# Batched weighted values, ordered opening loads, a three-piece output end and aligned buffers in a hybrid trunk kernel

### What is the reference?

```python
u = rms_norm(h, g_mix[i]) @ w_in[i]
c_b, c_c, c_x, p_in, q, k, v = jnp.split(u, SPLITS, axis=-1)
y_conv = c_b * causal_dwconv(c_c * c_x, w_conv[i])
y_pool = multiscale_pool(p_in, w_pool[i], pool_scale[i])
y_attn = stick_breaking_attention(to_heads(q), to_heads(k), to_heads(v))
...
h = h + jnp.concatenate([y_conv, y_pool, y_attn], axis=-1) @ w_out[i]
m = rms_norm(h, g_mlp[i]) @ w_up[i]
h = h + jnp.square(jax.nn.relu(m)) @ w_down[i]
return rms_norm(h, g_final)[:, N_META:]
...
# stick_breaking_attention, per query block
log_keep = jnp.where(mask, jax.nn.log_sigmoid(-z), 0.0)
between = lax.cumsum(log_keep, axis=3, reverse=True) - log_keep
a = jnp.where(mask, jnp.exp(jax.nn.log_sigmoid(z) + between), 0.0)
outs.append(jnp.einsum("bhqk,bhkd->bhqd", a, v[:, :, :end]))
```

### Which lines change?

The weighted values are computed at four places (after the suffix sums of slots 3, 7 and 11, and at the end) for three or four tiles each, in place of one tile a slot; the weights have five buffers in place of two. In the opening, tile 1 of x is loaded in two parts, loads wait for named earlier ones, and the rows for the norm are loaded between them, with their squares taken in ScalarE's loop; TensorE goes through the first tile four blocks at a time. The last MLP block is summed in pieces of 512, 256 and 256 columns into three banks and stored in three pieces, one of them issued by ScalarE. Two regions and one feature buffer begin at other addresses, and the values' weights have a longer row step. The diff, with context cut:

```diff
...
 SUM_BANKS = (5, 6)
+LAST_CUTS = [(0, 512), (512, 256), (768, 256)]
+LAST_BANKS = (5, 6, 1)
+OUT_CUTS = [(0, 352), (352, 288), (640, 384)]
...
 CW = 1024
+LINE = 256
+WV_STEP = ATTN + LP % (LINE // 4)
...
+    cursor[0] += (LINE // 2 - cursor[0]) % LINE
     XT = region(2 * KT * LP * 4)
...
     KF = region(2 * K_SPLIT * 4)
+    cursor[0] += (LINE // 2 - cursor[0]) % LINE
     RING = region(3 * 2 * CW * 4)
...
     row = [at(f"row{i}", [P, D], F32, VR + i * D * 4) for i in range(ROW_RING)]
-    wv_hi = at("wv_hi", [P, KT, ATTN], F32R, AR)
-    wv_lo = at("wv_lo", [P, KT, ATTN], F32R, AR + KT * ATTN * 4)
+    wv_hi_rows = at("wv_hi", [P, KT, WV_STEP], F32R, AR + N_META * 4)
+    wv_lo_rows = at("wv_lo", [P, KT, WV_STEP], F32R, AR + N_META * 4 + KT * WV_STEP * 4)
+    wv_hi, wv_lo = wv_hi_rows[:, :, 0:ATTN], wv_lo_rows[:, :, 0:ATTN]
     v_all = at("v_all", [P, NB + 1, ATTN], F32, VR)
...
     q_tok = at("q_tok", [P, ATTN], F32, o + 16384)
-    a_buf = at("a_buf", [P, 2, BANK], F32, o + 16384)
+    a_buf = [at(f"a_buf{i}", [P, BANK], F32, i) for i in (o + 16384, o + 18432, KR + 2 * KHALF - BANK * 4, o + 24576, o + 26624)]
     later = at("later", [P, 2, 2, PW], F32, o + 20480)
...
     feat_mixed = at("feat_mixed", [P, 2, 4, P], F32R, FEAT)
-    feat_attn = [at("feat_attn0", [P, 2, 2, P], F32R, o + 2240), at("feat_attn1", [P, 2, 2, P], F32R, FEAT + 2 * 4 * P * 4)]
+    feat_attn = [at("feat_attn0", [P, 2, 2, P], F32R, o + 9 * LINE), at("feat_attn1", [P, 2, 2, P], F32R, FEAT + 2 * 4 * P * 4)]
...
     def parts(n):
-        if n < V_CHUNKS:
-            return tuple(w[:, 2 * n:2 * n + 2, :].rearrange("p k n -> p (k n)") for w in (wv_hi, wv_lo))
         hi, lo = ring_b[n % RING_B] if n < DEEP_AT else ring_deep[(n - DEEP_AT) % RING_DEEP]
...
     UNIT_CONV = UNITS.index(("cc", 0))
-    X_PARTS = [(0, 0, HEAD_X), (0, HEAD_X, 256), (0, HEAD_X + 256, LP - HEAD_X - 256)] + [(k, 0, LP) for k in range(1, KT)]
+    X_PARTS = [(0, 0, HEAD_X), (0, HEAD_X, 256), (0, HEAD_X + 256, LP - HEAD_X - 256)] + [(1, 0, LP - BANK), (1, LP - BANK, BANK)]
+    X_PARTS += [(k, 0, LP) for k in range(2, KT)]
     FIRST = sum(k == 0 for k, _, _ in X_PARTS)
     WARM_STEPS = 10
+
+    def part_of(k, c=LP):
+        return next(n for n, (kk, c0, w) in enumerate(X_PARTS) if kk == k and c <= c0 + w)
...
         return view[0:rows(b), o:o + width(b)]
+
+    A_HOME = (0, 1, 2, 0, 1, 2, 3, 4, 0, 1, 3, 4, 0, 1)
+    WEIGH_AT = {3: (0, 1, 2), NT: (3, 4, 5, 6), 11: (7, 8, 9, 10), SLOTS: (11, 12, 13)}
+
+    def home_free(t):
+        return max((i for i in range(t) if A_HOME[i] == A_HOME[t]), default=-1) + 1
...
             sem("gained"), sem("stored"))
-        o_made = [sem("o_made0"), sem("o_made1")]
+        o_made = [sem("o_made0"), sem("o_made1"), sem("o_made2")]
...
             load_x(FIRST)
-            for j in range(1, V_CHUNKS):
-                load_chunk(j)
-                load_x(FIRST + 2 * j - 1)
-                load_x(FIRST + 2 * j)
+            load_x(FIRST + 1)
+            sp_eng.wait_ge(x_loaded[FIRST - 1], 16)
+            load_chunk(1)
+            sp_eng.wait_ge(x_loaded[FIRST], 16)
+            load_x(part_of(2))
+            sp_eng.wait_ge(raw_loaded[1], 16)
+            load_x(part_of(3))
+            sp_eng.wait_ge(x_loaded[part_of(2)], 16)
+            load_row(0)
+            load_chunk(2)
+            sp_eng.wait_ge(x_loaded[part_of(3)], 16)
+            load_x(part_of(4))
+            sp_eng.wait_ge(raw_loaded[2], 16)
+            load_row(1)
+            load_x(part_of(5))
+            sp_eng.wait_ge(x_loaded[part_of(4)], 16)
+            load_row(2)
+            load_chunk(3)
+            sp_eng.wait_ge(x_loaded[part_of(5)], 16)
+            load_x(part_of(6))
+            load_row(3)
+            sp_eng.wait_ge(raw_loaded[3], 16)
+            load_x(part_of(7))
+            load_row(4)
             sp_eng.dma_start(vec[:], vecs).then_inc(vec_loaded, 16)
...
                 sp_eng.dma_start(pool_w[r:r + HD, g // 2, r:r + HD], w_pool[g]).then_inc(map_loaded, 16)
-            for i in range(ROW_RING):
-                load_row(i)
             for n in range(Q_AT, CHUNKS):
...
                 if n == Q_AT:
-                    for i in range(ROW_RING, ROWS):
+                    for i in range(ROW_RING + 1, ROWS):
                         load_row(i)
...
                     sp_eng.dma_start(g_final_b[:], g_final.partition_broadcast(P)).then_inc(g_final_loaded, 16)
-            for n in range(2):
+            for n, (c0, w) in enumerate(OUT_CUTS[:2]):
                 sp_eng.wait_ge(o_made[n], 1)
-                sp_eng.dma_start(out[:, n * BANK:(n + 1) * BANK], o_buf[:, n * BANK:(n + 1) * BANK]).then_inc(stored, 16)
-            sp_eng.wait_ge(stored, 32)
+                sp_eng.dma_start(out[:, c0:c0 + w], o_buf[:, c0:c0 + w]).then_inc(stored, 16)
+            sp_eng.wait_ge(stored, 16 * len(OUT_CUTS))
...
             for k in range(KT):
+                if k >= KT - ROW_RING:
+                    square(k - KT + ROW_RING)
                 if k == 1 or k and k % 2 == 0:
...
                     nc.scalar.activation(xt_hl[:, 0, k, c0:c0 + w], x_part(i), ACT.Copy, scale=x_gain(k)).then_inc(x_hi_done, 1)
-            for i in range(ROW_RING):
-                square(i)
+            square(ROW_RING)
             split_hi(4)
-            for i in range(ROW_RING, ROWS):
+            for i in range(ROW_RING + 1, ROWS):
                 square(i)
...
                 act.wait_ge(s_ready, t + 1)
-                if t >= 2:
-                    act.wait_ge(a_used, t - 1)
+                if home_free(t):
+                    act.wait_ge(a_used, home_free(t))
                 r, w = trows(t), cols(t)
-                src, dst = psum[0:r, Z_BANKS[t % Z_RING], 0:w], a_buf[0:r, t % 2, 0:w]
+                src, dst = psum[0:r, Z_BANKS[t % Z_RING], 0:w], a_buf[A_HOME[t]][0:r, 0:w]
                 nc.scalar.activation(dst, src, ACT.Exp).then_inc(a_made, 1)
...
             nc.scalar.preload_act_table_set("sqrt_and_others")
-            for n in range(2):
+            for n, (c0, w) in enumerate(LAST_CUTS):
                 act.wait_ge(o_summed, n + 1)
                 act.wait_ge(ss2_made, n + 1)
-                nc.scalar.activation(junk[:, n * BANK:(n + 1) * BANK], o_sum[:, n * BANK:(n + 1) * BANK], ACT.Square,
+                nc.scalar.activation(junk[:, c0:c0 + w], o_sum[:, c0:c0 + w], ACT.Square,
                                      accum_out=stats[:, 4 + n:5 + n]).then_inc(ss2_made, 1)
-            act.wait_ge(ms3_made, 1)
-            act.wait_ge(ss2_made, 3)
-            nc.scalar.activation(stats[:, 7:8], stats[:, 5:6], ACT.Sqrt, bias=stats[:, 6:7], scale=1.0 / D).then_inc(sd3_made, 1)
+            act.wait_ge(ms3_made, 2)
+            act.wait_ge(ss2_made, 1 + len(LAST_CUTS))
+            nc.scalar.activation(stats[:, 9:10], stats[:, 6:7], ACT.Sqrt, bias=stats[:, 8:9], scale=1.0 / D).then_inc(sd3_made, 1)
             act.wait_ge(r3_made, 1)
-            act.wait_ge(gained, 2)
-            nc.scalar.activation(o_buf[:, BANK:D], o_gain[:, BANK:D], ACT.Copy, scale=stats[:, 8:9]).then_inc(o_made[1], 1)
+            act.wait_ge(gained, len(LAST_CUTS))
+            c0, w = OUT_CUTS[2]
+            nc.scalar.activation(o_buf[:, c0:c0 + w], o_gain[:, c0:c0 + w], ACT.Copy, scale=stats[:, 10:11]).then_inc(o_made[2], 1)
+            act.wait_ge(o_made[2], 1)
+            nc.scalar.dma_start(out[:, c0:c0 + w], o_buf[:, c0:c0 + w]).then_inc(stored, 16)
...
             dve.wait_ge(g_final_loaded, 16)
-            for n in range(2):
-                c = slice(n * BANK, (n + 1) * BANK)
+            for n, (c0, w) in enumerate(LAST_CUTS):
+                c = slice(c0, c0 + w)
                 dve.wait_ge(sum_ready, n + 1)
-                nc.vector.scalar_tensor_tensor(o_sum[:, c], psum[:, SUM_BANKS[n], :], stats[:, 2:3], h[:, c], ALU.mult,
-                                               ALU.add).then_inc(o_summed, 1)
+                if n < 2:
+                    d = slice(c0, c0 + BANK)
+                    nc.vector.scalar_tensor_tensor(o_sum[:, d], psum[:, LAST_BANKS[n], :], stats[:, 2:3], h[:, d], ALU.mult,
+                                                   ALU.add).then_inc(o_summed, 1)
+                else:
+                    nc.vector.scalar_tensor_tensor(o_sum[:, c], psum[:, LAST_BANKS[n], 0:w], stats[:, 2:3], o_sum[:, c], ALU.mult,
+                                                   ALU.add).then_inc(o_summed, 1)
                 dve.wait_ge(o_summed, n + 1)
                 nc.vector.tensor_tensor(o_gain[:, c], o_sum[:, c], g_final_b[:, c], ALU.mult).then_inc(gained, 1)
+                if n < 2:
+                    dve.wait_ge(ss2_made, n + 2)
                 if n == 0:
-                    dve.wait_ge(ss2_made, 2)
-                    nc.vector.tensor_scalar(stats[:, 6:7], stats[:, 4:5], 1.0 / D, EPS, ALU.mult, ALU.add).then_inc(ms3_made, 1)
```

(64 more changed lines are left out.)

### What did one profiled run look like?

One profiled execution on the slowest core, in us unless ns is written; L12 is line 12 of the kernel. 1 busy time (PEld: TensorE's weight loads), 2 busy tenths in 40 slices (PEclk: granted clock), 3 DMA queues, 4 the chain that ended last, 5 costly groups with the idle time before them and its releaser, 6 DMA issues.

```text
span 280.1 us, 3919 instructions; the slowest of 8 cores (274.5 to 280.1 us)
## 1 busy us (share of the span) xinstructions
PE 268.7 (96%) x1472; PEld 219.5 (78%) x1472; DVE 177.6 (63%) x242; ACT 169.0 (60%) x238; POOL 24.8 (9%) x42
## 2 busy tenths in 40 slices
PE   7799999999999999999999999999999999999991
PEld 2578888779999999999879656678888888877750
DVE  3367612537843116448964456998999788778883
ACT  3376576854302055155536676679989778678862
POOL 5000000002011013131232310000000000000000
PEclk9979999999999999999999999999999999999998
DMA  5999999639902000001380599999999999999701
GB/s 159 264 322 307 317 264 281 219 115 260 357 20 75 2 0 0 2 0 56 107 289 3 171 262 305 349 335 319 304 318 345 316 318 305 343 338 334 286 10 75
DMA packets 17075, 59.19 MB, mean 211 GB/s; under 512 B 2320, under 2 KB 2448, under 8 KB 17056
## 3 DMA queue, kind: packets, MB, share of 16 engines
q1 hardware_dynamic: 17056, 58.94, 66.2%
HBM read 58.41 MB, written 0.52 MB: 210 GB/s over the span
## 4 chain that ended last, share of the span: by engine, by line
PE 73%; DMA 18%; DVE 4%; ACT 3%; issue 1%; ACTq 0%; DVEq 0%
PE psum L1137 19%; PE psum L1035 14%; DMA raw<-w_all 14%; PE psum L1285 10%; PE psum L1308 5%; PE psum L1122 5%; PE psum L1231 3%; PE psum L1182 3%; PE psum L1214 3%; DMA x_raw<-xt 2%; DVE rc_lo L751 2%; PE psum L1168 2%; PE psum L1199 2%; PE psum L1083 2%; PE psum L1164 2%; DMA head<-head 1%
## 5 line engine op out<-in xcount | busy, mean ns | idle before, releaser
L751 DVE TENSOR_TENSOR rc_lo<-raw,rc_hi 128x1024 fp32r<-128x1024 f32 x49 | 57.8, 1221 | 13.5 <-ACT rc_hi L557 13.3
L557 ACT ACTIVATE rc_hi<-raw 128x1024 fp32r<-128x1024 f32 x49 | 49.8, 1052 | 8.0 <-DMA raw<-w_all 7.9
L1137 PE MATMUL psum<-xt_hl,rb_hi 128*128 128x320 f32 (+2 forms) x224 | 51.3, 317 | 0.2 <-DVE k_tail L833 0.2
L751 DVE TENSOR_TENSOR rb_lo<-raw,rb_hi 128x1024 fp32r<-128x1024 f32 x33 | 39.7, 1222 | 14.5 <-ACT rb_hi L557 14.0
L557 ACT ACTIVATE rb_hi<-raw 128x1024 fp32r<-128x1024 f32 x33 | 34.2, 1055 | 12.1 <-PE psum L1137 7.5
L1137 PEld LDWEIGHTS psum<-xt_hl,rb_hi 128*128 128x128 f32 x224 | 37.9, 188 | 0.6 <-issue 0.4
L1035 PE MATMUL psum<-wv_hi,xt_hl 128*128 128x512 f32 x112 | 36.4, 406 | 1.8 <-DVE xt_hl L768 1.8
L1137 PE MATMUL psum<-xt_hl,rb_lo 128*128 128x320 f32 (+2 forms) x112 | 35.3, 315 | 0.0
L1035 PEld LDWEIGHTS psum<-wv_hi,xt_hl 128*128 128x128 f32 x112 | 21.8, 194 | 7.2 <-issue 2.2
L661 ACT ACTIVATE a_buf<-psum 128x384 f32<-128x384 f32 (+5 forms) x14 | 7.1, 504 | 27.9 <-PE psum L1199 23.4
L1035 PE MATMUL psum<-wv_lo,xt_hl 128*128 128x512 f32 x56 | 22.5, 401 | 0.0
(11 more groups left out here) (194 smaller groups left out, 480.3 us busy)
## 6 DMA issues: line engine op xcount, KB each, us to landing
raw<-w_all SPq DMA_DIRECT2D x91, 512.0 KB, 15.7
row<-x_rows SPq DMA_DIRECT2D x9, 512.0 KB, 6.3
x_raw<-xt SPq DMA_DIRECT2D x7, 520.0 KB, 11.0
x_tok<-x_rows SPq DMA_DIRECT2D x1, 512.0 KB, 5.3
g_final_b<-g_final SPq DMA_DIRECT2D x1, 512.0 KB, 15.1
out<-o_buf SPq DMA_DIRECT2D x2, 256.0 KB, 2.2
head<-head SPq DMA_DIRECT2D x1, 396.0 KB, 3.8
x_raw<-xt SPq DMA_DIRECT2D x1, 256.0 KB, 4.8
```

The source lines that it names most:

```text
L557: nc.scalar.activation(parts(n)[0], raw[raw_slot(n)][:], ACT.Copy).then_inc(hi_done, 1)
L751: nc.vector.tensor_tensor(lo, raw[raw_slot(n)][:], hi.bitcast(F32), ALU.subtract).then_inc(lo_done, 1)
L1137: ins = nc.tensor.matmul(dst, w, x, start=(k == 0 and i == 0), stop=(k == KT - 1 and i == len(passes) - 1))
```

### How fast was the old version?

| | |
|---|---|
| time, median of 3 (range) | 279.4 us (278.67 to 279.54) |
| profiled execution, its own time | 281.91 us |
| its span (slowest core; all cores) | 280.1 us (274.5 to 280.1) |
| granted TensorE clock, share of full, all cores | 0.989 to 0.996 |
| busy PE / DVE / ACT / POOL | 96% / 63% / 60% / 9% |
| chain that ended last | PE 73%, DMA 18%, DVE 4%, ACT 3% |
| TensorE waits, longest | L1035 1.8 us, L1051 1.3 us, L1057 0.9 us |
| opening's values, L1035, piece of the chain | from 14.11 us, 40.48 us, 168 matmuls |
| matmul of 512 columns, mean, L1285 low weights | rc ring 390 ns, rb ring 395 ns |
| same, L1308 low weights | rc ring 391 ns, rb ring 395 ns |

### Did it help?

The kernel now needs 1.6% more time.

The changed kernel takes 284.75 us (median of 4; 283.1 to 285.25) against 279.11 us before (278.67 to 279.54), a ratio of 1.0159 with a 95% interval of 1.0129 to 1.0188. The kernel became slower: by 5.6 us between the two medians, by 3.6 to 5.2 us if the ratio's interval is taken of 279.11.

A forecast was written before the change was run, and what follows sets the result against it. The prediction took TensorE, 96% busy, to bound the kernel. 279.4 less 4.5 (opening), 1.8 (weighted values), 0.5 (end) and 0.4 (alignment) gave about 272.2 us, range 269.2 to 275.8.

The forecast's parts named there:

- Keeping fewer loads in flight: Opening loads: fewer under way, so the second feature tile comes sooner, in two parts ahead of weights not yet needed.
- the opening to give 4.5 us: Opening: gap, slow stretch and most of a 0.9 us wait should go, about 4.5 us in all.
- nearly unbroken from there: From the opening to the MLP: TensorE runs almost without gaps, so buffers come free that much sooner; no separate size.
- the gap of 1.8 us and the slow stretch: Second feature tile: TensorE idles 1.82 us before 14.11, then matmuls at roughly half pace cost about 1.8; both should go.
- The strongest way to the other side: Opening: loads waiting in order come too late, gap and slow stretch recur at later tiles, about 281 us; slower 0.05.
- Weighted values: Projections right behind weighted values: fourteen returns become four, 10 x 0.18 us, 1.8 us saved on TensorE.
- End and addresses: Last output sum: about 0.5 us saved after split costs; alignment between 0 and 1 us, entered as 0.4.

### Why was the prediction wrong?

**The cause.** The kernel became slower (284.75 us in place of 279.11) because nine waits between the opening loads in SyncE's queue left the transfer engines underfed: 225 GB/s between 7 and 35 us in place of 303, on the slowest cores. The rows for the norms and the first query weights, which stand behind those loads in the same queue, arrived 7 to 9 us later (last square of a row done at 53.8 in place of 46.6). So ScalarE began to save the values, that is to copy them out of PSUM scaled by the norms, at 58.70 us in place of 50.12, and TensorE, done with the values at 50.4, stood still for 10.2 us until the first banks were free. The changed kernel without those nine waits took 274.87 to 276.38 us, ratio 0.9883 to the kernel before, against 1.0159 with them. With the waits kept and only the rows moved back behind the opening it took 283.49 and 285.66 us, so the loss does not come from the rows between the loads.

**Where the prediction went wrong.** Two steps failed, both in the opening. Keeping fewer loads in flight was counted only as a way to get one tile sooner, and the lower rate for all that follows was put at nothing; it was a quarter of the rate. And it expected the opening to give 4.5 us "with TensorE nearly unbroken from there to the MLP". What it said of the tiles came true: the gap of 1.8 us and the slow stretch went, and TensorE finished the values at 50.4 us in place of 54.6. The second step that failed is "nearly unbroken from there", where 10.2 us were lost: it followed TensorE's next tile and not the next thing TensorE needs. Before a value bank is free, ScalarE must have all row squares and, by the order of its program, three chunks of query weights, and these come behind all the opening's bytes. In the kernel before, the saves began at 47.6 to 50.4 us, 1.8 to 4.5 us ahead of TensorE's end of the values. A TensorE that is 4 us earlier meets them, even if the loads run at full rate. The norms themselves were ready at 54.63 us; whether saves placed ahead of the third chunk's split would have begun some 3 us earlier (the split before it ended at 55.53) was not tried.

**The opening had less to give even without the waits.** The 4.5 us were read off the slowest core of the kernel before, and its slow stretch of 1.8 us was a granted clock of half from 14.7 to 18.1 us, which none of the other seven cores had; their gap before the second tile was 0 to 1.3 us in place of 1.8. By medians of the cores TensorE ended the values at 52.3 us before and at 50.2 after, 2.1 us earlier. Without the nine waits the second group of keys was reached at 74.3 to 78.4 us, median of the cores 75.7, against 76.3 to 79.4, median 77.3, before: 1.6 us, not 4.5, and up to 2.1 us of TensorE's time were still spent waiting for a save.

**The strongest way to the other side** was named as loads that wait in order and arrive too late for each tile, so that the gap recurs at later tiles, for 281 us. The direction and the suspect, the waits, were right and the place wrong: TensorE lost only 0.5 us to late tiles of x on the slowest core.

**The clock.** On the slowest core the granted clock fell in the hole, at 52.4 us, to 0.50 of full speed, the lower of the two levels, 1.2 GHz. It rose again at 66.0, behind matmuls that ran from 60.58 on. The 16 matmuls of the meta rows, which come first behind the hole, took 6.40 us against 3.70 before, so the standstill cost some 2.7 us more. The Trainium skill, "TensorE: Matmul & The Clock Gate", section "What's actually happening", says that the throttled state is the default and that activity releases it; the fall without matmuls and the rise behind them agree.

**Weighted values.** The prediction gave 1.8 us for ten returns fewer. First logits to h took 75.14 us before and 72.7 after, 2.4 us less on every core, and stayed at 75.1 when the opening alone was changed. The mechanism was right. The term was undersized by 0.6: it priced only the way out of the weighted values, and their own pieces on the chain shrank as well, from 7.29 us in thirteen pieces to 6.51 in four (1.8 and 0.8 would be 2.6; the remaining 0.2 is not accounted for).

**End and addresses.** From the last sum to the end the span is 0.6 us shorter, but the first sum and the last lie 0.4 us further apart (2.66 us before, 3.09 after), so about 0.2 us remains where 0.5 was forecast. The cut matmuls themselves cost little: by the trace the last one ends 2.63 us behind the start of the first sum before and 2.72 after. The other 0.3 us is the last sum, which stands behind a step of VectorE for the norm of the second piece (277.38 us, 0.16 us) and starts when that is done. The matmuls on the second ring, 395 ns before, take 390 ns like those on the first; no run separates an effect on the total from the rest.

**The sum without the waits.** With the old load order and all the rest of the change the kernel took 273.12 and 273.31 us, near the 272.2 that was forecast; the agreement is luck in part, as the division is another. By medians of the cores it is 2.4 us in the slots, 1.8 up to the second group of keys (75.5 against 77.3, from the tile in two parts, the new matmul order and the addresses together), and 0.7 between h and the last output sum (95.0 against 95.7).

### What carries over to other kernels?

Ordering loads by need with waits in the issuing queue costs rate: here three transfers of mostly 512 KB under way at a time gave 210 to 277 GB/s (all cores of the three kernels with the waits, 7 to 35 us), and a queue that was not held back, with nine or more under way, 296 to 321. Everything behind the waits in the same queue pays. Put needed loads first and let the queue run; the Trainium skill, "DMA: Bandwidth & Descriptors", section "Rules for kernel authors", advises to issue a transfer early and wait on it late, and these runs agree: 274.87 to 276.38 us without the nine waits, 283.1 to 285.25 with them. A time read off the slowest core is checked against the other cores before it becomes a term. Before a stage is credited with an earlier end, follow what its successor waits for besides it: here a chain through ScalarE that was 1.8 to 4.5 us from binding.

### What was not expected of the hardware?

- Tiles brought by the waiting order were on time, but for 0.5 us, at three quarters of the transfer rate (225 GB/s against 303); the loss showed only from 50 us on, in a wait for ScalarE.
- The same load order gave waits of 3.5 us on one core and 10.2 us on another of the same execution: the spans lay between 274.6 and 282.7 us, where the changed kernel with the old load order gave 269.6 to 271.4.
- Leaving matmuls of 64 output rows for full ones costs about 0.2 us each time (1.18 against 0.98 us for eight matmuls of 144 columns).
